# A decoder layer on eight cores: the second group's x loads wait for the key weights, and GpSimd scales w_o later

### What is the reference?

```python
h    = LN(x) * (1 + scale1) + shift1              # shift1, scale1, gate1, ... = SiLU(c) @ w_ada + b_ada
proj = h @ w_in                                   # GLA q,k,v,r, low-rank gate | SWA q,k,v | branch gates
y_a  = rms_norm(gla_chunked(qa, ka, va, log_a)) * silu(ra)     # state S_t = diag(a_t) S_{t-1} + k_t^T v_t
qb, kb = partial_rope(qb), partial_rope(kb)       # first 16 of the 64 numbers of each head are rotated
y_b  = swa_with_sinks(qb, kb, vb, sinks)          # window of 128, 16 query heads, 2 key heads
y    = sigmoid(g_a) * y_a + sigmoid(g_b) * y_b
x    = LN_1(alpha * x + gate1 * (y @ w_o))
h2   = LN(x) * (1 + scale2) + shift2
x    = LN_2(alpha * x + gate2 * (gelu(u_gate) * u_val @ w_down))   # u = causal depthwise conv3(h2 @ w_up)
```

### Which lines change?

Two edits. SP waits for the landing of `w_k` before it issues the four x loads of the second group (and with them all that follows in SP's order). And the places of the first four products of w_o on GpSimd move behind the step that rotates the first run's queries; the last four stay behind the first scaling of the state.

```diff
-POOL_JOIN = {("kv", 0, 0): [("wo", 0, 0), ("wo", 0, 1)], ("qb", 0, 1): [("wo", 0, 2)], ("ln", 1, 0): [("wo", 0, 3)],
-             ("D", 0, 0): [("wo", 0, kc) for kc in range(4, 8)]}
+POOL_JOIN = {("qb", 0, 1): [("wo", 0, kc) for kc in range(4)], ("D", 0, 0): [("wo", 0, kc) for kc in range(4, 8)]}
@@ sync_program
             const(d_sink, sink_bc[:, :], sinks_d.partition_broadcast(128))
+            sy.wait_ge(d_w[("k", 0)].sem, d_w[("k", 0)].of())
             for i in GROUPS[1]:
                 load_x(i - NPRE)
```

### What did one profiled run look like?

How to read it: one execution, slowest core, us unless ns; L and a number is a source line. 1 busy time by engine, 2 the same in 40 slices (tenths; PEclk the granted TensorE clock), 3 DMA queues, 4 the chain that set the end, 5 groups by cost and what they waited for, 6 DMA issues and landing times.

```text
span 2613.3 us, 50619 instructions; the slowest of 8 cores (2603.5 to 2613.3 us)
## 1 busy us (share of the span) xinstructions
PE 2356.4 (90%) x14231; PEld 1170.0 (45%) x14486; DVE 1876.9 (72%) x3832; ACT 1524.0 (58%) x3289; POOL 1128.2 (43%) x1542
## 2 busy tenths in 40 slices
PE   1788879999999999999999993799999999999997
PEld 1333444544454445445544543344444444444443
DVE  3567647777777777777777774678787878778785
ACT  1666646666666666666666663455464746455462
POOL 3122053444344445434443441355555554555554
PEclk9899989999999999999999995899999999999999
DMA  9997122443422122200000034411111020211101
GB/s 176 164 184 140 41 89 40 78 64 61 70 50 50 25 50 49 45 22 34 34 34 18 34 114 131 144 59 57 61 42 68 33 81 25 73 49 49 49 33 49
DMA packets 75538, 174.38 MB, mean 67 GB/s; under 512 B 7465, under 2 KB 44841, under 8 KB 74578
## 3 DMA queue, kind: packets, MB, share of 16 engines
q1 hardware_dynamic: 48274, 128.10, 14.7%
q0 software_dynamic: 26992, 43.03, 12.2%
HBM read 180.03 MB, written 51.40 MB: 89 GB/s over the span
## 4 chain that ended last, share of the span: by engine, by line
PE 60%; DVE 14%; ACT 11%; issue 9%; DMA 3%; POOL 2%; DVEq 1%; ACTq 0%; another core or an unknown queue 0%; POOLq 0%; SPq 0%
PE bank L997 21%; PE bank L803 15%; PE bank L1009 11%; ACT P L1030 2%; DVE mrow L1557 2%; DVE bank L1552 2%; DMA w_ga<-w_ada 2%; DVE ya L1633 2%; ACT sq L1030 2%; ACT L1030 2%; PE bank L906 1%; PE bank L824 1%; ACT hp L1030 1%; DVE stats L1418 1%; DVE PTc L1645 1%
## 5 line engine op out<-in xcount | busy, mean ns | idle before, releaser
L997 PE MATMUL bank<-h2T,w_up 128*128 128x512 bf16 x2759 | 611.9, 381 | 24.0 <-DVE acc L1749 14.8
L997 PEld LDWEIGHTS bank<-h2T,w_up 128*128 128x128 bf16 x2816 | 275.7, 98 | 358.3 <-issue 31.4
L1009 PE MATMUL bank<-w_down_sb,fbuf 128*128 128x512 bf16 x1376 | 305.0, 379 | 1.8
L1746 DVE SCALAR_TENSOR_TENSOR acc<-bank,cw,acc 128x511 f32<-128x511 f32 x352 | 261.6, 743 | 44.6 <-ACT acc L1030 36.3
L1030 ACT ACTIVATE acc<-bank,cb,cw 128x512 f32<-128x512 f32 x352 | 272.1, 778 | 32.4 <-POOL fbuf L1966 30.6
L1749 DVE SCALAR_TENSOR_TENSOR acc<-bank,cw,acc 128x510 f32<-128x510 f32 x352 | 263.5, 749 | 37.0 <-DVE acc L1746 0.5
L1966 POOL TENSOR_TENSOR fbuf<-acc,acc 128x512 bf16<-128x512 f32 x176 | 223.9, 1272 | 32.0 <-ACT acc L1030 27.5
L1826 POOL TENSOR_TENSOR rn<-mv,small 128x1 f32<-128x1 f32 x162 | 37.1, 229 | 464.6 <-DVE mv L1423 463.6
L1009 PEld LDWEIGHTS bank<-w_down_sb,fbuf 128*128 128x128 bf16 x1408 | 136.9, 98 | 161.5 <-issue 0.6
L1030 ACT ACTIVATE halo<-bank 128x2 f32<-128x2 f32 x352 | 60.2, 171 | 229.0 <-PE bank L997 166.9
L1552 DVE COPY_PREDICATED bank<-cst,bank 128x256 f32<-128x256 int32 x264 | 110.9, 420 | 111.4 <-PE bank L906 111.3
(11 more groups left out here) (251 smaller groups left out, 4762.6 us busy)
## 6 DMA issues: line engine op xcount, KB each, us to landing
xr<-x_main SPq DMA_DIRECT2D x33, 512.0 KB, 4.8
s_x<-xr SPq DMA_DIRECT2D x33, 512.0 KB, 3.9
xa<-s_x SPq DMA_DIRECT2D x33, 512.0 KB, 3.4
xb<-s_x SPq DMA_DIRECT2D x32, 512.0 KB, 3.4
out<-xb SPq DMA_DIRECT2D x32, 512.0 KB, 2.6
xr<-x_pre SPq DMA_DIRECT2D x31, 512.0 KB, 8.6
s_up<-w_up POOLq DMA_DIRECT2D x8, 1408.0 KB, 16.8
w_up<-s_up SPq DMA_DIRECT2D x11, 1024.0 KB, 9.6
```

The lines of the kernel that those rows point to most:

```text
L997: m = te.matmul(bk[:, :], lhsT=w_up[c // 4][:, kc, (c % 4) * 128:(c % 4 + 1) * 128], rhs=h2T[:, kc, :], start=(kc == 0), stop=(kc == KC - 1))
L1009: m = te.matmul(bk[:, :], lhsT=fbuf[:, kk, s * 128:(s + 1) * 128], rhs=w_down[:, kk, half * 512:(half + 1) * 512], start=(kk == 0), stop=( ...
L1746: done(ve.scalar_tensor_tensor(out=a[:, 1:512], in0=bk[:, 0:511], scalar=cw[:, 1, c:c + 1], in1=a[:, 1:512], op0=ALU.mult, op1=ALU.add), v ...
```

### What were the times without the change?

| | |
|---|---|
| median of 3 runs | 2614.7 us (2613.18 to 2625.93) |
| profiled execution, slowest core | span 2613.3 us (cores 2603.5 to 2613.3) |
| TensorE busy | 2356.4 us, 90% |
| VectorE, ScalarE, GpSimd busy | 72%, 58%, 43% |
| chain that ended last | PE 60%, DVE 14%, ACT 11%, issue 9%, DMA 3%, POOL 2% |
| TensorE in the first slice of 65 us | one tenth busy |

### What happened to the run time?

The edit hardly moved the run time (-0.33%).

| | before | after |
|---|---|---|
| median of 9 runs each, on one chip | 2614.71 us | 2607.82 us |
| ratio, with its 95% interval | | 0.9967 [0.9955, 0.998] |
| profiled execution: its own time | 2613.3 us span | 2607.46 us, span 2605.9 us |
| cores of that execution | 2603.5 to 2613.3 us | 2599.3 to 2605.9 us |

The medians lie 6.9 us apart, and the ratio, 0.33% or 8.6 us less, is within the 0.5% that the prediction called no change, with an interval that leaves out 1. The median after is 2.8 us above the 2605 of the prediction. Runs in which the cores of one half of the chip had a lower clock are left out of this ratio and of the others, and so are such cores of a profile (6 and 7 of e1, 4 to 7 of e11).

The account below looks back on a forecast made before the run. TensorE, busy for 90% of the 2613.3 us span, bounds the kernel, so gains lie where it waits. Products 10.65 - 1.1 = 9.5 us, x's wait 0: span 2603.8, with 1.4 to the median 2605 us; range 2598 to 2611.

Parts of the forecast that it names:

- 9.5 + 0: Whole program: 9.5 us gained by moving the products of w_o, nothing by the wait ahead of the x loads.
- The wait of 8.56 us and the clock behind it: Main stage's first run: TensorE's wait for rotated queries goes, and 2.09 us of slower matmuls behind it; together 10.65 us.
- The products' own schedule: GpSimd, main stage: the eighth product ends near 364.3, 6 us ahead of VectorE's first `PTc`, costing TensorE's path nothing.
- What the moved products cost VectorE: Main stage: one `negm` on VectorE is held by GpSimd's fifth product, 2.1 us instead of 1.1; 1.1 us lost.
- I take 1.1 us off: Main stage: the deduction for one `negm` held until 355.6 by GpSimd's fifth product, leaving 9.5 of 10.65 us.
- The Trainium skill's rule on the shared port: VectorE instructions with two SBUF inputs and GpSimd instructions reading SBUF exclude each other; the loss could be 2.34 us.
- x's wait: Head of the program: w_k lands 7.3 us earlier, but VectorE's running sum waits for x's statistics; net nothing.
- Rival 1: Head: x lands sooner, four tiles in about 12 us, and the wait gains 3 to 4.6 us; 2600 to 2602, chance 0.22.
- Rivals 2 to 4: x later or w_k hardly earlier, 2608 to 2614 (0.12); x loads crawl, 2623 (0.04); rotation not awaited, 2614 (0.02).

Follow-up runs that it names:

- e1: The kernel before with only SP's wait for w_k ahead of the second group's x loads added; ratio 0.9979 [0.9958, 1.0001].
- e11: The changed kernel without the wait for w_k and with the four flag multiplications on ScalarE instead of VectorE; ratio 0.9964 [0.9948, 0.998].
- e5: The changed kernel with GpSimd's last four products of w_o replaced by a memset after the same waits; one time, 2605.65 us.
- e8: The changed kernel with the second run's four flag multiplications on ScalarE instead of VectorE; ratio 0.996 [0.9942, 0.9978].
- e6: The changed kernel with VectorE's two running sums of the first group ahead of the second group's statistics; ratio 0.9959 [0.9943, 0.9974].
- e3: The changed kernel with six products of w_o, not four, ahead of the state's scaling and two behind it; ratio 0.9962 [0.9942, 0.9982].

### Why the prediction came out as it did

The sum was 9.5 + 0; the stages gave 10.5 - 3.1 - 0.7 = 6.7 us. The time fell into the range, which was laid out for what x might do; one term of the sum was too small by a factor of three. Step by step:

- **The wait of 8.56 us and the clock behind it: right.** Forecast 10.65, mean 10.5 over the cores. TensorE goes from its matmuls of w_r to the transposes without a wait, and no other input was late (`qT`, `sil`, `Tm`).
- **The products' own schedule: right.** Eighth product forecast to end at 364.3, measured 363.5 on core 2 and 365.0 in the mean. `PTc` stood at 373.4 on core 2, 9.9 us behind it, where 6 were forecast. The cover is not as large everywhere: on cores 3 and 6 the product ended at 369.2 and 370.2 and `PTc` followed 3.0 us later, VectorE having waited 0.4 us for the rotated key that GpSimd makes behind the products.
- **What the moved products cost VectorE: wrong in size, and for the most part other instructions than the one named.** This is the term that was mis-sized: 1.1 us forecast, 3.1 measured. The step "I take 1.1 us off" looked at one `negm`, which is the one that a row of before showed held. It was held much as forecast on three cores (1.50 on core 2, 1.61 and 1.55 on cores 0 and 4, 2.1 forecast), but not on the other five; in the mean it took 0.71 us, and 0.90 before. So this `negm` by itself cost nothing more. But the same row of GpSimd stands beside everything else that VectorE does in those 12 us. On core 2 of before the flag multiplications lie behind GpSimd's last product and show nothing of it; core 6 of before had one of 1.70 us beside the gain of the branch. The loss was up to 6.4 us on a core. It is made of a second `negm` on some cores, one to three flag multiplications at 1.6 to 2.5 us in place of 0.35, and the clock's lower level, which is about half of it in the mean and which the forecast gave back only for the first run. The rows of TensorE on core 0 carry it: the longer wait for `P` 4.48 - 4.34 = 0.1, the new one 2.60, the matmuls at the lower level 5.30 - 3.62 = 1.7, together 4.4 of the 5.0 by which its second run grew (40.54 to 45.55). e5 and e8 show the cause of the waiting from two sides; why the clock stayed low on core 7, whose waits hardly grew, stays open.
- **The Trainium skill's rule on the shared port.** The prediction used it for instructions with two SBUF inputs only. The Trainium skill, page "SBUF — State Buffer", section "Who interferes with whom", also counts in a VectorE instruction with one input where it runs in a mode that takes both ports, `tensor_scalar` among them, and says that a GpSimd instruction that only writes doesn't hold one with two inputs. Both halves agree with e5: `negm` was free inside a memset (0.17), while the flag multiplication was held by one (0.81 against 0.35). That the flag multiplication ran in such a mode is inferred from this alone. The orders of the two engines and the trace of before could have told this blind: they show which of VectorE's instructions follow within reach of the products, and how long each takes when left alone.
- **x's wait: right, 0 forecast, 0 measured** (+0.2 us on the running sum; the further 0.5 of the stage is within what two executions differ by). w_k was to land at 57.3 and landed at 57.2 on core 2; the last x was to be ready 15 us after and was ready at 72.47, 15.1 us after the loads were issued at 57.33; the sum was to stand at 73.9 and stood at 73.99. That the mechanism is VectorE's order is shown by e6.
- **Rival 1** (x lands sooner) would have read 71 on the sum; the mean is 73.6, and core 1's 69.3 is no case of it, since w_k landed early there too, at 52.6. By the rule of turns between queues packet by packet (the Trainium skill, page "DMA: Bandwidth & Descriptors", section "Queues, rings and completion order") x should have had four fifths of the bytes. Here are the DMA queues of the changed kernel, core 2, 63 to 69 us (packets, MB, share):

```profile
q1 hardware_dynamic: 362, 1.31, 61.0%
q0 software_dynamic: 359, 0.36, 43.7%
```

The trace agrees: while both had work, the two queues moved the same number of packets, and x had 1.31 of 1.67 MB, 78%. At that rate the four tiles would take 9.6 us. What the rival's 12 us left out is the start: SP issued from 57.33 on, and from 57 to 60 us all 513 packets were GpSimd's; the first tile landed 8.0 us after its issue. Why x started so late no run shows. Rivals 2 to 4 did not occur.

Core 2 alone went from 2613.3 to 2601.9, 11.4 us, which looks like the forecast come true. It is luck: 11.0 - 2.8 - 0.7 = 7.5 us come from the stages that the change touches, and 3.8 from the rest of the program, where nothing changed and the mean of the cores stayed at 2210.2. The slowest core of the next execution is another one, and core 0, the slowest after, is one that lost 5 us in the second run.

### To carry to other kernels

When work of one engine moves earlier, list what it newly stands beside on an engine that can hold it, here VectorE beside GpSimd, instruction by instruction with each one's time when left alone. Look most of all at short instructions that in the old kernel lay just behind the other engine's long ones.

Delaying one transfer for another pays only if no engine's order puts the use of the delayed data ahead of the work that the other one frees. Where it does, swap the order first; e6 shows 6.7 us of stage time behind a change of one list.

Moving more of the long instructions ahead (e3) is no mend where their loads pace them, since the work that is put behind them is all that comes later.

### What did the runs show of the hardware?

- A `negm` or a flag multiplication on VectorE that starts beside a `tensor_tensor` of GpSimd ends with it, within 0.02 to 0.16 us: 363.50 and 363.48, 365.73 and 365.58. It shows as a long instruction, not as a wait. On core 0 a flag multiplication that alone takes 0.35 took 2.36.
- It goes the other way too. `Tm`, four instructions of GpSimd, took 4.61 us with the change and 3.63 before; VectorE had an instruction with two SBUF inputs (`RA`) from 348.17 to 349.51, when `Tm` was to start at 348.40.
- The update of the state (L1587), which has one operand in PSUM and stands between the held ones, took 0.47 or 0.48 us in these rows.
- Four ScalarE instructions with SBUF on both sides took 1.69 us together beside GpSimd's product and its gain of the branch (e8, core 5), and 1.69 where GpSimd was done with both (core 1).
- Two DMA queues that both had work moved packets one for one (362 and 359 in 6 us), so the queue with the larger packets had 78% of the bytes.
- The same matmuls of a run of the main stage took 34.4 us of TensorE's time at a mean granted clock of 0.96 and 40.2 at 0.81 (core 7, before and after).
